# One tile form for the expert products: three slabs of 32 tokens in four lanes, rows turned by VectorE

**Trace summary.** The page is one execution under the profiler, slowest core; times in us unless marked ns, Lnnn a source line. Parts: engine busy times, 40 slices in busy tenths (PEclk is TensorE's granted clock), DMA queues, the critical chain, the costliest instruction groups (busy, mean ns, idle before and its releaser), DMA issues. The chain is left out here.

```text
span 1317.9 us, 34090 instructions
## 1 busy us (share of the span) xinstructions
PE 1260.1 (96%) x15190; PEld 994.6 (75%) x15190; DVE 644.9 (49%) x1211; ACT 363.6 (28%) x789; POOL 118.1 (9%) x111
## 2 busy tenths in 40 slices
PE   6999999999999999999999799999999999999994
PEld 6999999999999787888876566666666666666651
DVE  6456566589998346777776122222222222222236
ACT  6434335222343153333331011111111111111114
POOL 2011011000000022111112100000000000000022
PEclk9999999999999989999998899999999999999998
DMA  6135665674544495767527999999999999999997
GB/s 243 49 122 153 171 187 145 210 209 152 155 134 132 129 338 173 227 209 228 179 82 245 316 398 416 411 410 417 415 415 415 419 417 416 421 416 407 431 419 289
DMA packets 153835, 366.42 MB, mean 278 GB/s; under 512 B 53472, under 2 KB 109024, under 8 KB 141552
## 3 DMA queue, kind: packets, MB, share of 16 engines
q1 hardware_dynamic: 143808, 329.75, 69.0%
q0 software_dynamic: 5888, 20.97, 4.2%
q10 hardware_dynamic: 4032, 14.16, 2.8%
HBM read 295.48 MB, written 69.37 MB: 277 GB/s over the span
## 5 line engine op out<-in xcount | busy, mean ns | idle before, releaser
L1246 PE MATMUL ps<-u_hi,w_hi 128*128 128x344 f32 (+1 forms) x712 | 235.6, 331 | 0.1
L1246 PE MATMUL ps<-u_lo,w_hi 128*128 128x344 f32 (+1 forms) x712 | 231.7, 325 | 0.0
L1246 PE MATMUL ps<-u_hi,w_lo 128*128 128x344 f32 (+1 forms) x712 | 230.9, 324 | 0.0
L1246 PEld LDWEIGHTS ps<-u_hi,w_hi 128*128 128x128 f32 x712 | 136.4, 192 | 5.1 <-issue 3.3
L1246 PEld LDWEIGHTS ps<-u_hi,w_lo 128*128 128x128 f32 x712 | 136.3, 191 | 0.0
L1246 PEld LDWEIGHTS ps<-u_lo,w_hi 128*128 128x128 f32 x712 | 136.2, 191 | 0.0
L2978 ACT ACTIVATE y_out<-ps 64x512 f32<-64x512 f32 x64 | 37.9, 592 | 207.8 <-PE ps L3322 207.4
L3066 DVE SCALAR_TENSOR_TENSOR hid<-act,ps 128x128 f32<-128x128 f32 x32 | 9.2, 288 | 163.8 <-ACT act L2969 163.8
L3075 DVE COPY y_out<-ps 32x256 f32<-32x256 f32 x126 | 53.1, 421 | 49.0 <-PE ps L3332 47.7
L3322 PE MATMUL ps<-down_w,h_t 128*64 128x512 f32 x336 | 75.7, 593 | 0.6 <-issue 0.6
L2915 POOL DMA_INDIRECT x_rows<-u_rows,slot_row x30 | 27.4, 913 | 430.9 <-PE ps L3275 430.0
(11 more groups left out here) (451 smaller groups left out, 2406.6 us busy)
## 6 DMA issues: line engine op xcount, KB each, us to landing
down_w<-in_moe_w_down SPq DMA_DIRECT2D x21, 2048.0 KB, 39.4
first_down_raw<-in_moe_w_down SPq DMA_DIRECT2D x11, 2048.0 KB, 39.4
second_up_raw<-in_moe_w_up SPq DMA_DIRECT2D x11, 2048.0 KB, 36.3
gate_w<-in_moe_w_gate SPq DMA_DIRECT2D x10, 2048.0 KB, 33.3
up_w<-in_moe_w_up SPq DMA_DIRECT2D x10, 2048.0 KB, 36.3
gate_raw<-in_moe_w_gate SPq DMA_DIRECT2D x10, 2048.0 KB, 33.3
up_raw<-in_moe_w_up SPq DMA_DIRECT2D x10, 2048.0 KB, 36.3
second_gate_raw<-in_moe_w_gate SPq DMA_DIRECT2D x10, 2048.0 KB, 33.2
```

The costliest lines, as they stand in the source:

```text
L1246: mm = pe.matmul(z_of(n, r_), w[n % 3][:, k_, :], a[:, k_, c0:c1], start=(k_ == 0 and i == 0), stop=(k_ == KD - 1 and i == 2))
```

**Old kernel.**

| what | before |
|---|---|
| median of three runs | 1316.92 us |
| the profiled execution: its own time / its span | 1319.76 us / 1317.9 us |
| TensorE busy | 1260.1 us (96% of the span) |
| VectorE / ScalarE busy | 644.9 us / 363.6 us |
| HBM traffic over the span | 277 GB/s |
| a load of `down_w`, 2048 KB: issue to landing, median | 39.4 us |
| a load of `gate_w` / `up_w`: the same | 33.3 us / 36.3 us |

**Computes.**

```python
def run_block(args):                      # a block of rows of one expert
    xb, e = args
    hid = jax.nn.silu(xb @ w_gate[e]) * (xb @ w_up[e])     # 1024 -> 512
    return hid @ w_down[e]                                 # 512 -> 1024
...
out = jnp.zeros((T, D_), u.dtype).at[row_tok].add(y_rows * row_w[:, None])
```

**Change tried.** All 96 rows now go in three slabs of 32 rows, each in four lanes of 32 columns. VectorE turns the gathered rows and the hidden rows in 32x32 blocks from SBUF to SBUF, and the rows of `w_down` are ordered on the host to fit. The turn of the loop on TensorE is gate of e, down of e-1, up of e. The four matrices that were loaded at the start of the experts' block, and the gather of the third expert's rows, are issued at the end of the mixing's block. The last expert's hidden rows and stores go slab by slab.

```diff
@@ mixing's block, SyncE, GpSimd, VectorE, TensorE
                 sp.dma_start(second_raw[1][:], d["moe_w_up"][1]).then_inc(sem("w_up_loaded1"), 16)
-                sp.wait_ge(sem("x_rows_loaded1"), 16)
+                sp.dma_start(gate_raw2[:], d["moe_w_gate"][2]).then_inc(sem("w_gate_loaded2"), 16)
+                sp.dma_start(down_raw1[:], d["moe_w_down"][1]).then_inc(sem("w_down_loaded1"), 16)
+                sp.dma_start(up_raw2[:], d["moe_w_up"][2]).then_inc(sem("w_up_loaded2"), 16)
+                sp.dma_start(down_raw2[:], d["moe_w_down"][2]).then_inc(sem("w_down_loaded2"), 16)
...
-                for b in range(2):
+                for b in range(3):
                     pool.indirect_dma_start(x_rows[b][0:CAP, :], None, u2_dram, ...
...
+                for j in range(3):
+                    turn_slab(dve, x_rows[0], x_t[0], j).then_inc(sem("x_turned"), 1)
...
+                for j in range(3):
+                    pe.wait_ge(sem("x_turned"), j + 1)
+                    slab_product(pe, ps, 0, j * P, j, x_t[0], first_raw[0]).then_inc(sem("gate_done"), 1)
@@ new functions
+def turn_slab(dve, rows, turned, j):
+    for g in range(4):
+        ins = dve.transpose(turned[g * 32:(g + 1) * 32, :, j * 32:(j + 1) * 32],
+                            rows[j * 32:(j + 1) * 32, :].rearrange("t (k q f) -> t k q f", q=4, f=32)[:, :, g, :])
+    return ins
+def slab_product(pe, ps, bank, at, j, left, right):
+    blocks, lane_width = right.shape[1], right.shape[2] // 4
+    for k in range(blocks):
+        for lane in range(4):
+            mm = pe.matmul(ps[lane * 32:(lane + 1) * 32, bank, at:at + lane_width], left[:, k, j * 32:(j + 1) * 32],
+                           right[:, k, lane * lane_width:(lane + 1) * lane_width], start=(k == 0), stop=(k == blocks - 1))
+    return mm
@@ experts' block, SyncE
+                for e in range(NE):
+                    b = e % BUFS
+                    if e + 3 < NE:
+                        sp.wait_ge(sem("gate_done"), SLABS * (e + 1))
+                        load("gate", gate_w, wg_v, e + 3, b)
+                    if e > 0 and e + 2 < NE:
+                        sp.wait_ge(sem("down_done"), SLABS * e)
+                        load("down", down_w, wd_v, e + 2, (e + 2) % BUFS)
+                    if e + 3 < NE:
+                        sp.wait_ge(sem("up_done"), SLABS * (e + 1))
+                        load("up", up_w, wu_v, e + 3, b)
@@ VectorE
+                def hidden(e):
...
+                    dve.scalar_tensor_tensor(slabs_of(hid[:]), slabs_of(act_half[:]), 0.5, ps[:, UP:UP + SLABS, 0:P], ALU.mult, ALU.mult).then_inc(sem("hid_ready"), 1)
...
+                    dve.transpose(h_t[:].rearrange("p c (j t) -> p j c t", t=32), hid[:].rearrange("p (j c f) -> p j c f", j=SLABS, f=32)
+                                  ).then_inc(sem("h_t_ready"), 1)
...
                 def body(e):
...
+                    half_in(e)
+                    if e + 2 < NE:
...
+                            dve.wait_ge(sem(f"x_rows_loaded{(e + 2) % BUFS}"), 16 * ((e + 2) // BUFS + 1))
+                            dve.wait_ge(sem("up_done"), SLABS * e)
+                            turn_x(e + 2, (e + 2) % BUFS)
                     if e > 0:
...
+                        for j in range(SLABS):
+                            y_high(e - 1, pb, j)
+                    if e < NE - 1:
+                        hidden(e)
+                    else:
+                        last_hidden(e)
@@ TensorE
+                def gate(e, b):
+                    for j in range(SLABS):
+                        pe.wait_ge(sem("x_turned"), SLABS * e + (j + 1))
+                        slab_product(pe, ps, GATE, j * P, j, x_t[b], gate_w[b]).then_inc(sem("gate_done"), 1)
...
                 def body(e, b, n):
                     pb, pn = one_before(b, n)
                     if not is_at(e, 0):
-                        x_ready(e)
+                        pe.wait_ge(sem("act_half_ready"), e)
                         pe.wait_ge(sem(f"w_gate_loaded{b}"), 16 * (n + 1))
-                        gate_first(e, b)
+                        gate(e, b)
+                        pe.wait_ge(sem(f"w_down_loaded{pb}"), 16 * (pn + 1))
+                        pe.wait_ge(sem("h_t_ready"), e)
+                        down(e - 1, pb)
                     pe.wait_ge(sem(f"w_up_loaded{b}"), 16 * (n + 1))
-                    up_first(e, b)
...
-                    turn_hid(e)
+                    up(e, b)
```

More of the change, by code:

```diff
@@ L252, in layer @@
         first_down_raw = nc.alloc_sbuf_tensor_at("first_down_raw", [P, KE, D], F32, offset=weights_at + 4 * MATRIX)
+        gate_raw2, up_raw2 = (nc.alloc_sbuf_tensor_at(f"third_{n}_raw", [P, KD, DE], F32, offset=weights_at + (6 + i) * MATRIX) for i, n in enumerate(("gate", "up")))
+        down_raw1, down_raw2 = (nc.alloc_sbuf_tensor_at(f"{n}_down_raw", [P, KE, D], F32, offset=weights_at + i * MATRIX) for n, i in (("second", 5), ("third", 8)))
         x_rows = [nc.alloc_sbuf_tensor_at(f"x_rows{b}", [P, D], F32, offset=weights_at + 9 * MATRIX + b * 4 * D) for b in range(3)]
@@ L1470, in mix @@
     second_raw, first_down_raw, x_rows, x_t, inv_dram = (env[k] for k in ("second_raw", "first_down_raw", "x_rows", "x_t", "inv_dram"))
+    gate_raw2, up_raw2, down_raw1, down_raw2 = (env[k] for k in ("gate_raw2", "up_raw2", "down_raw1", "down_raw2"))
     BIG = 1e30
@@ L2772, in dispatch_and_experts @@
         sb("first_x_turned", BUFS, KD, CAP)
-        h_t = sb("h_t", 3 * P)
-        act1, hid1, act2, hid2 = sb("act1", 2 * P), sb("hid1", 2 * P), sb("act2", P), sb("hid2", P)
+        h_t = sb("h_t", KE, CAP)
+        gated, act_half, hid = sb("gated", 3 * P), sb("act_half", 3 * P), sb("hid", 3 * P)
         y_out = [sb(f"y_out{b}", D) for b in range(BUFS)]
@@ L2802, in dispatch_and_experts @@
         from_block, in_extra = sb("from_block", 2 * NTR, EXTRA + 1), sb("in_extra", 2 * NTR, EXTRA)
-        GATE1, UP1, GATE2, HIDDEN, X_AT, DOWN1, DOWN2 = 0, 1, 3, 2, 4, 6, 7
-        UP2_AT, HALF, QUARTER = 3 * P, DE // 2, DE // 4
+        GATE, UP, DOWN, ROWS = 0, 1, 4, 7
+        SLABS, WIDE = 3, 3 * P
         def run_triples(eng, body):
@@ L2818, in one_before, with y_lane, slabs_of @@
             return (b - 1) % BUFS, (n - 1 if b == 0 else n)
-        def two_after(b, n):
-            return (b + 2) % BUFS, (n + 1 if b > 0 else n)
+        def y_lane(j, lane):
+            return ps[lane * 32:(lane + 1) * 32, DOWN + j, 0:256]
+        def slabs_of(ap):
+            return ap.rearrange("p (j n) -> p j n", j=SLABS)
         def over_extra(eng, body, begin=None, end=None):
@@ L2854, in load @@
                     sp.dma_start(matrices[b][:], one(view, e)).then_inc(sem(f"w_{name}_loaded{b}"), 16)
[L2856 to L2869, removed]
-                sp.dma_start(gain[:], d["norm_final"].partition_broadcast(P)).then_inc(sem("last_gain_loaded"), 16)
[L2871 to L2875, removed]
-                    if e + 3 < NE:
-                        gate_up(e + 3, e % BUFS)
-                    down(e + 2, (e + 2) % BUFS)
-                sp.wait_ge(sem("up2_done"), NE - 2)
+                sp.dma_start(gain[:], d["norm_final"].partition_broadcast(P)).then_inc(sem("last_gain_loaded"), 16)
+                for e in range(NE):
+                    b = e % BUFS
+                    if e + 3 < NE:
+                        sp.wait_ge(sem("gate_done"), SLABS * (e + 1))
[6 more added lines that the diff above has]
+                        load("up", up_w, wu_v, e + 3, b)
+                sp.wait_ge(sem("up_done"), SLABS * (NE - 2))
                 for t in range(NTR):
@@ L2918, in _ @@
                 pool.memset(eps[:], 1e-6).then_inc(sem("eps_ready"), 1)
-                for e in range(2, NE):
+                for e in range(BUFS, NE):
                     bring_x(e)
@@ L2925, in more @@
                 def more(n):
-                    pool.wait_ge(sem("x_turned"), NE)
+                    pool.wait_ge(sem("x_turned"), SLABS * NE)
                     pool.wait_ge(sem("more_row_ready"), n)
@@ L2957, in _ @@
             def _(act):
[L2958 to L2965, removed]
@@ L2981, in store, with gated_in, y_low @@
[L2981 to L2984, removed]
+                def gated_in(e):
+                    act.wait_ge(sem("gate_done"), SLABS * (e + 1))
+                    act.activation(gated[:], ps[:, GATE, 0:WIDE], ACT.Tanh, scale=0.5).then_inc(sem("gated_ready"), 1)
+                def y_low(e, b, j):
+                    act.wait_ge(sem("down_done"), SLABS * e + (j + 1))
+                    for lane in range(2):
+                        ins = act.activation(y_out[b][j * 32:(j + 1) * 32, lane * 256:(lane + 1) * 256], y_lane(j, lane), ACT.Copy)
+                    ins.then_inc(sem("y_low_out"), 1)
@@ L2986, in weight_exps, with store @@
+                def store(e, b, first=0, last=SLABS):
+                    act.wait_ge(sem("y_low_out"), SLABS * e + last)
```

(219 more changed lines are left out.)

81 lines of the change are left out of this document (18 added, 63 removed).

**Predicted.** TensorE and the DMA engines were both taken to bound the expert loop, its period staying near 17 us. Only 6 us gained at the end counted: 1317 - 6 = 1311 us, range 1297 to 1319 us.

**Outcome.** The kernel now needs 15.1% more time.

The change makes the kernel slower: 1516.39 us, the median of four runs (1514.17 to 1519.77), against 1316.95 us. The ratio is 1.1515, with a 95% interval of 1.1482 to 1.1548. The profiled execution has a span of 1512.3 us.

The account below looks back on a forecast made before the run.

Parts of the forecast that it names:

- the sum: TensorE's steady expert loop: a slab's gate and up take 3.52 us, its down 1.84 us, three slabs 16.1 us.
- On the other side: The forecast's slower case: VectorE's 32x32 turning delays hidden products 0.2 us each period, 6 us in all, ending at 1323 us.

**Why the prediction was wrong.**

The prediction said 1311 us, a small gain; the kernel took 1516.39 us. The main cause is that TensorE waits for its own instructions. The change cuts the products into more and smaller instructions, 480 matmul records for an expert instead of 251. Their loop over three experts no longer stays with TensorE: each turn has to bring some 180 KB of instructions in blocks of 16 KB (2880 instructions of 64 bytes). A block holds 128 matmul records, 4.3 us of work, but beside the full weight loads 128 records took 6.4 us. From 800 to 1440 us TensorE stopped 70 times, 153 us in all, each time until 1.2 to 1.9 us after an instruction transfer had landed. With the old product forms put back and everything else of the change kept, the kernel took 1321.0 us, 1.0016 times the time before (0.9988 to 1.0044), and no such transfer was left in the loop.

Point by point:

- *TensorE needs 16.1 us for an expert's three slabs, against 16.99 us, as the products stay as long.* This is the step that failed. The length of one product was right: gate, up and down of an expert still take about 5.3 us each where no gap cuts them. But the sum took them as following one another without a stop; it priced columns, never counted instructions, and so put the bringing of instructions at nothing. That term measured 5.7 us of stops for an expert from 800 to 1440 us, and some 2.0 us more for the work at a lower clock behind them. The timeline of before could have warned: it shows a slab's gate as 64 records and the larger two-lane product as 32. An instruction that does half the work needs its successors twice as fast, and they come by the same DMA engines as the weights.
- *TensorE waits for weights, and the loop keeps a period near 17 us.* Wrong for the change: the period is 23.2 us in one turn of the loop and 23.9 us on the mean from 800 to 1440 us (26.8 experts); from 1000 to 1100 us TensorE is idle for 25 us and the DMA share falls to 0.78. With the old forms put back it holds: DMA share 1.01 at 414 GB/s, TensorE waits for down matrices by name, and the period is 17.1 us.
- *The change takes the transposes off TensorE, 1.1 us of each period, and this brings nothing in the loop, as no fewer bytes move.* Right, as the run with the old forms shows: without the transposes on TensorE it is no faster than before.
- *A TensorE that is ahead gains 6 us at the end, because the last down matrix has landed 8.4 us before its use.* Not seen. In the run with the old forms that load was issued at 1237.8 us, 5.4 us earlier than before, and took 39.8 us instead of 25.9; it landed at 1277.6 us, 8.5 us later than before, so the slack was gone. Why it took longer no run shows. Its products began only at 1279.67 us: TensorE stood for 3.65 us there, and what it waited for last was VectorE's turning of the last hidden rows.
- *On the other side, VectorE's turning holds back the hidden products in each period and costs 6 us.* The wrong danger. None of the changed kernel's 70 stops names VectorE. In the run with the old forms VectorE was busier (65 of 100 us) than in the changed kernel (40), and TensorE waited for it once from 800 to 1285 us, at the last expert: 2.1 us beyond the landing of the weight. A cost of a few us is within the interval of that run (0.9988 to 1.0044).

How the loss divides: with loads of an eighth or a quarter of each matrix the changed kernel took 1347.84 us, so 168.5 us of the loss are there only while the instructions come beside full weight loads. With TensorE's loop written out it took 1484.91 us, so 31 us go to the loop's jump back. Each of these two is a single run, and they do not have to add up, as they were not tried together. The lower granted clock behind the stops is part of the loss: it is 0.88 in the changed kernel's loop from 1000 to 1100 us, 0.96 with light loads, 1.00 before. A transfer itself takes about 1.0 us with full loads as with light ones, so what is late beside full loads is its start; when it is requested, and what holds it back, the trace does not show.

**What to carry to other kernels.**

Before cutting products into smaller tiles, count the instructions that one turn of a loop will hold, and the work in 128 matmul records; if the loop is brought again and the work of a block is shorter than the time in which blocks come beside the other transfers (here 4.3 us against 6.4 us), the engine stops, however well the columns fill it. With 8.7 us of work in a block, bringing every instruction cost 0.7% here. Gaps put down to "issue" that stand multiples of about 128 records apart, in the middle of products, are the mark of it, and the instruction row of the DMA queues confirms it. Where the DMA engines were already full, work taken off TensorE bought nothing.

**What the runs showed of the hardware.**

- TensorE's loop of three experts with 251 or 240 records each (about 1500 instructions) shows no q8 transfer in 100 us of the loop; with 480 records each (2880) it shows 19, of 16 KB.
- TensorE began again 1.2 to 1.9 us after a transfer had landed, at each of the 70 stops from 800 to 1440 us of the changed kernel. One transfer takes about 1.0 us, beside full weight loads (median 0.99 us) and beside light ones (0.96 us).
- Behind a stop of 3.46 us the granted clock was 0.50, the level of 1.2 GHz, for 3.57 us of products; 68 records ran in that time, and 159 in 4.00 us at 1.00.
- Straight code is not free of it: the changed kernel written out stops at 127 and 128 records as its loop does, or at multiples of that, with 16 transfers in 100 us. The kernel before, written out, takes 11 transfers in 100 us and only 0.7% more time.
- The transfers are small: 19 of them are 1.2% of the DMA engines' time in 100 us, while TensorE stands idle for 25% of its own.
- VectorE's turn of one 32x256 block, partition group to partition group, takes 434 ns, and twelve of them 5.40 us for an expert. That is hidden in this loop: none of TensorE's 70 stops names VectorE.
